# The last four modulation parts of a two-block layer: from TensorE products to ScalarE products and GpSimd additions

## The chip, the cores and the metric

The kernel runs on one core of one Trainium2 chip, in float32 throughout, as one launch. The metric is the device time of an execution in microseconds (us).

## What is computed

The reference is a transformer layer in two blocks for 512 tokens of width 1024. The first block is steered by a conditioning vector `c` of 1024 numbers. Its activated form is multiplied by a matrix of 1024 x 6144, and the product is cut into six parts of 1024:

```python
sc = jax.nn.silu(c)
shift1, scale1, gate1, shift2, scale2, gate2 = jnp.split(sc @ w_mod[l] + b_mod[l], 6, axis=-1)
h = modulate(rms_norm(x, norm1_g[l]), shift1, scale1)
y, yc = token_mixer(h, hc, P, last)
x = x + gate1[:, None, :] * y
```

The first two parts are needed before anything else and are made at the start. The last four (`gate1`, `shift2`, `scale2`, `gate2`) are needed only after the token mixer. The token mixer holds, among others, an attention of 8 heads, 512 queries and 768 keys (512 latent, 256 context): scores, softmax, weighted sum of the values.

## The kernel before, in words

The engines' programs are written out by hand, stage by stage. Each stage is a block with one queue of instructions for each engine, and semaphores order them across engines. A queue runs strictly in order: what stands behind a waiting instruction waits as well.

Weights come from HBM as chunks of 1 MB (128 partitions x 4 x 512 float32) through a ring of four slots. The sync engine (SP) issues the transfer of chunk k once the semaphore `used` has counted k - 3 chunks (`Ring.issue_until`, L87).

**The attention stage** (`attention_stage`, called by `latent_attention_stage`) walks over 32 steps, one for each head and each tile of 128 queries, with a tail of three. In step `a` the engines do this, in the order of their queues:

- TensorE: the scores of step `a` (L1397, 128 x 768 into two PSUM banks, after the exponential of step a - 2), then what `beside` asks for, then six transposes of the softmax of step a - 2 (L1407), and, when a - 3 is the last tile of a head, that head's product with the values (L263, six matmuls). The last falls in every fourth step, from step 6.
- VectorE: what `beside` asks for, the row maximum of step `a` (L1450), the scaled and negated maximum (L1456), the reciprocal of the row sum of step a - 1 (L1461), the normalisation of step a - 1, in SBUF (L1463), and the copy of the transposes of step a - 2 out of PSUM (L1471).
- ScalarE: the exponential of step `a` with its row sum (L1427), then what `beside` asks for, and every fourth step the copy of a head's output (L1436).
- GpSimd: two subtractions for the next stage (`Split.low`, L130). They wait for ScalarE's copies in steps 29 and 31 (`Split.high`, L124).

**The modulation** rides beside this as the class `LaterMods`. Its 4096 columns are eight groups of 512, and each group is two chunks of 512 rows, so 16 chunks. For a group TensorE uses steps 4g and 4g + 1 for the products (`mod_products`, L316: for each of four tiles of 128 rows a matmul whose stationary operand is a 128 x 32 piece of the activated `c` and whose moving operand is a 128 x 512 piece of the chunk, each to its own 32 partitions of one PSUM bank). In step 4g + 2 ScalarE copies the bank to SBUF (L463). In step 4g + 3 TensorE sums over the partitions and turns the row into columns (`mod_turn`, L323: four matmuls with the row as the stationary operand). At the head of step 4g + 4 VectorE adds the bias `b_mod` (L473). The next group's first products wait for that addition. `used` is counted by TensorE behind the products of a chunk.

A float32 matmul shows as two records in the trace, so four matmuls are "x8".

Of the kernel before, what the change touches and what calls it, by code (L numbers as in the profile page):

```python
# [10 lines left out]
ACT = mybir.ActivationFunctionType  # L11
AX = mybir.AxisListType

P = 128
# [7 lines left out]
HALF = 512  # L22
# [9 lines left out]
VEC_AT = {}  # L32
# [16 lines left out]
class Ring:  # L49


    def __init__(self, nc, ctx):
        self.slots = [ctx.enter_context(nc.sbuf_tensor(f"weights{i}", [P, 4 * HALF], F32)) for i in range(RING)]
        self.arrived = [ctx.enter_context(nc.semaphore(f"arrived{i}")) for i in range(RING)]
        self.used = ctx.enter_context(nc.semaphore("used"))
        self.plan = []
        self.issued = 0
# [33 lines left out]
class Split:  # L91
# [25 lines left out]
    def high(self, K, act, n):  # L117
        if n is None:
            return
        r, i = self.ring, self.order[n]  # L120
        act.wait_ge(r.arrived[n % RING], r.arrival(n))
        if i >= self.slots:
            act.wait_ge(self.spent, i - self.slots + 1)
        act.activation(flat(self.part(K, n, 0)), flat(r.view(n)), ACT.Copy).then_inc(self.hi_done, 1)  # L124
# [8 lines left out]
    def wait(self, pe, n):  # L133
        pe.wait_ge(self.ready, self.order[n] + 1)
# [98 lines left out]
def chunk_products(K, pe, split, n, out, pairs, kt, start, stop, release=False, before=None):  # L233

    hi, lo = split.part(K, n, 0), split.part(K, n, 1)
    for k in range(kt):
        if before:
            before(k)
        l_hi, l_lo, r_hi, r_lo = pairs(hi, lo, k)
        ins = pe.matmul(out, l_hi, r_hi, start=(start and k == 0), stop=False)  # L240
        if release and k == 0:
            ins.then_inc(K.ring.used, 1)
        pe.matmul(out, l_hi, r_lo, start=False, stop=False)  # L243
        ins = pe.matmul(out, l_lo, r_hi, start=False, stop=(stop and k == kt - 1))  # L244
    return ins
# [14 lines left out]
def accumulate(pe, out, pairs):  # L260

    for n, (l, r) in enumerate(pairs):
        last = pe.matmul(out, l, r, start=(n == 0), stop=(n == len(pairs) - 1))  # L263
    return last
# [22 lines left out]
def arrived(K, pe, n, count=2):  # L287

    for k in range(n, n + count):
        pe.wait_ge(K.ring.arrived[k % RING], K.ring.arrival(k))  # L290
# [7 lines left out]
def router_loads(K):  # L298

    w, b, upto, slot_no = router_views(K)  # L300
    T = K.T
    return [(w, T["router_w"].rearrange("(t p) e -> p t e", p=P)), (b, T["router_b"].broadcast_to([P, NEXP])),
            (upto, T["k_upto"]), (slot_no, T["k_slot_no"])]
# [9 lines left out]
def mod_products(K, pe, h, w, bank):  # L313

    for k in range(4):
        ins = pe.matmul(K.ps[32 * k:32 * k + 32, bank, :], K.sc[:, h * 4 + k, :], w[:, k, :], start=(h == 0),  # L316
                        stop=(h == 1))
    return ins


def mod_turn(K, pe, rows, bank, at):
    for c in range(4):
        ins = pe.matmul(K.ps[:, bank, at + 2 * c:at + 2 * c + 2], rows[:, c * P:(c + 1) * P], K.both, start=True,  # L323
                        stop=True)
    return ins


def mod_stage(K):
# [4 lines left out]
    n0 = r.first("mod")  # L333
    GROUPS = 4
    sc, rows = K.sc, K.at(64, 2, HALF)
    x_stats = NormStats(K, signals[0:4], K.xT, S, K.at(96, KD, S), K.rstd_x, 3)
    c_stats = NormStats(K, signals[4:8], K.hcT, NCTX, K.at(112, KD, NCTX), K.rstd_c, 4)
    with K.nc.Block() as block:
        @block.sync
        def _(sp):  # L340
# [6 lines left out]
            sp.dma_start(K.hcT, T["ctxT"].rearrange("(t p) n -> p t n", p=P)).then_inc(ctx_in, 16)  # L347
            r.issue_until(sp, n0 + 2 * GROUPS)
            for dst, src in router_loads(K):
                sp.dma_start(dst, src).then_inc(inputs_in, 16)  # L350
            r.issue_until(sp, n0 + 2 * GROUPS + RING)
            sp.wait_ge(inputs_in, 64)

        @block.scalar
        def _(act):
            act.wait_ge(loaded, 16)
            act.wait_ge(zeroed, 1)
            act.activation(sc[:, :, 0], K.vecs[:, VEC_AT["c"]:VEC_AT["c"] + 8], ACT.Silu).then_inc(act_ready, 1)
            act.activation(sc[:, :, 1], K.vecs[:, VEC_AT["c_ctx"]:VEC_AT["c_ctx"] + 8], ACT.Silu)\
                .then_inc(act_ready, 1)  # L360
            for g in range(GROUPS):
                act.wait_ge(r.used, n0 + 2 * g + 2)
                if g == 1:
                    act.wait_ge(modded, 1)
                if g >= 2:
                    act.wait_ge(turned, g - 1)
                act.activation(rows[:, g % 2, :], K.ps[:, 1 + g % 2, :], ACT.Copy).then_inc(rows_copied, 1)
                if g == 0:
                    act.wait_ge(x_in, 16)
                    for t in range(KD):  # L370
                        x_stats.square(act, t)
                    act.wait_ge(ctx_in, 16)
                    for t in range(KD):
                        c_stats.square(act, t)
                if g == 1:
                    x_stats.root(act)
                if g == 2:
                    c_stats.root(act)

        @block.tensor  # L380
        def _(pe):
# [3 lines left out]
            def turn(g):  # L385
                pe.wait_ge(rows_copied, g + 1)
                mod_turn(K, pe, rows[:, g % 2, :], 0, 8 * g).then_inc(turned, 1)

            for g in range(GROUPS):
                if g >= 2:  # L390
# [11 lines left out]
                if g == 1:  # L402
                    for t in range(KD):
                        c_stats.add(pe, t)
            turn(GROUPS - 1)

# [25 lines left out]
class LaterMods:  # L432
# [3 lines left out]


    GROUPS = 8
    BANK = 7

    def __init__(self, K, signals, kb):
        self.K, self.rows = K, K.at(kb, HALF)
        self.rows_copied, self.turned, self.added = signals[:3]
        self.n0 = K.ring.first("mod2")
        self.m = K.mods[:, :].rearrange("p (j b) -> p j b", b=2)

    def pe(self, pe, a):
        K, g = self.K, a // 4
        if a % 4 < 2 and g < self.GROUPS:
            n = self.n0 + 2 * g + a % 4  # L450
            arrived(K, pe, n, 1)
            if a % 4 == 0 and g >= 1:
                pe.wait_ge(self.added, g)
            mod_products(K, pe, a % 4, K.ring.view(n), self.BANK).then_inc(K.ring.used, 1)
        if a % 4 == 3 and g < self.GROUPS:
            pe.wait_ge(self.rows_copied, g + 1)
            mod_turn(K, pe, self.rows, self.BANK, 0).then_inc(self.turned, 1)

    def act(self, act, a):
        if a % 4 == 2 and a // 4 < self.GROUPS:  # L460
            g = a // 4
            act.wait_ge(self.K.ring.used, self.n0 + 2 * g + 2)
            act.activation(self.rows, self.K.ps[:, self.BANK, :], ACT.Copy).then_inc(self.rows_copied, 1)  # L463

    def dve(self, dve, a):
        K = self.K
        if a % 4 == 0 and 1 <= a // 4 <= self.GROUPS:
            g = a // 4 - 1
            j = 16 + 4 * g
            dve.wait_ge(self.turned, g + 1)  # L470
            bm = K.vecs[:, VEC_AT["b_mod"] + j:VEC_AT["b_mod"] + j + 4]
            pv = K.ps[:, self.BANK, 0:8].rearrange("p (j b) -> p j b", b=2)
            dve.tensor_tensor(self.m[:, j:j + 4, 0], pv[:, :, 0], bm, ALU.add).then_inc(self.added, 1)  # L473
            if g == self.GROUPS - 1:
                dve.wait_ge(self.added, self.GROUPS)
                g2 = K.vecs[:, VEC_AT["norm2_g"]:VEC_AT["norm2_g"] + 8]
                dve.scalar_tensor_tensor(K.gain2, self.m[:, 32:40, 0], 1.0, g2, ALU.add, ALU.mult)\
                    .then_inc(self.added, 1)
                dve.wait_ge(self.added, self.GROUPS + 1)


def mod_col(K, part, t, b=0):
# [873 lines left out]
def attention_stage(K, heads, nk, scores, values, dest, scale, tmp, beside=None, issue=None, split=None,  # L1356
# [6 lines left out]
    beside = beside(others) if beside else None  # L1363
# [4 lines left out]
    with K.nc.Block() as block:  # L1368
        @block.gpsimd
        def _(pool):  # L1370
            if lead:
                beside.pool(pool)
            for n in first:
                split.low(K, pool, n)
# [233 lines left out]
class HiddenLayers:  # L1608
# [11 lines left out]
    def pool(self, pool):  # L1620
        T = self.K.T
        for dst, src in ((self.pos, T["k_pos"]), (self.w1, T["hy_pos_w1"]), (self.w2, T["hy_pos_w2"]),
                         (self.cols, T["hy_cols"])):
            pool.dma_start(dst, src).then_inc(self.K.loaded, 16)
# [2420 lines left out]
```

## Time and profile before

| | |
|---|---|
| device time, median of 3 runs | 2368.32 us (2364.11 to 2369.72) |
| span of the profiled execution | 2368.4 us |
| TensorE busy | 2178.0 us (92% of the span) |
| VectorE busy | 1125.5 us (48%) |
| ScalarE busy | 871.6 us (37%) |
| GpSimd busy | 552.9 us (23%) |

The page of the profile gives no time of the profiled execution beside its span; the span lies inside the range of the runs. Times inside the trace count from the span's start. The attention stage begins at 351.5 us and its last matmuls end at 492.2 us. Busy time of TensorE counts matmuls in flight, and its ends are modelled.

### The profile page before, as it was taken

Reading aid. Unit: us, or ns where it says so; the run is one execution under the profiler, and the core shown is the slowest. Engines: PE = TensorE matmul, PEld = TensorE weight load, DVE = VectorE, ACT = ScalarE, POOL = GpSimd, SP = SyncE. Lnnn points to the kernel's source line nnn. Section 1 sums busy time; section 2 is a strip of 40 time slices with the busy share of each in tenths; the row PEclk is TensorE's granted clock in tenths of the full one; section 3 lists DMA queues with packets and bytes.
Section 4 is the critical chain, followed back from the end, with each engine's and each line's share of the span. In section 5 each row is a group of like instructions: output and inputs, shape, how many; then the busy total and the mean of one; then the engine's idle time right before and its main releaser. Section 6 shows DMA issues by size and latency. Waiting matters only on the chain. (4 is left out here: it accounts for less than half of the span.)

```text
span 2368.4 us, 23692 instructions
## 1 busy us (share of the span) xinstructions
PE 2178.0 (92%) x9468; PEld 1638.1 (69%) x9468; DVE 1125.5 (48%) x1447; ACT 871.6 (37%) x1124; POOL 552.9 (23%) x176
## 2 busy tenths in 40 slices
PE   6999999999879999879999979899799988999997
PEld 3767855565348887767777747687388876887885
DVE  3344446735772234348888656405722245223223
ACT  4431223324223222337777636624422223211211
POOL 1320110031004344010000013430244432543440
PEclk9995899999989999879999989999899999999999
DMA  6232124421013232269999942331023232322210
GB/s 236 89 106 111 47 70 142 143 76 61 0 36 125 80 107 98 72 231 346 372 387 380 345 139 84 98 90 45 1 89 98 89 107 89 107 90 88 91 51 36
DMA packets 174702, 299.15 MB, mean 126 GB/s; under 512 B 8927, under 2 KB 66474, under 8 KB 174600
## 3 DMA queue, kind: packets, MB, share of 16 engines
q1 hardware_dynamic: 169256, 279.40, 34.6%
q0 software_dynamic: 3040, 9.93, 1.2%
q10 hardware_dynamic: 2304, 8.39, 0.9%
q8 instruction: 72, 1.18, 0.2%
q14 instruction: 30, 0.25, 0.0%
HBM read 274.57 MB, written 23.13 MB: 126 GB/s over the span
## 5 line engine op out<-in xcount | busy, mean ns | idle before, releaser
L130 POOL TENSOR_TENSOR region<-weights,region 128x2048 fp32r<-128x2048 f32 (+2 forms) x94 | 365.7, 3892 | 958.7 <-ACT region L124 774.6
L240 PE MATMUL ps<-region 128*128 128x512 f32 (+1 forms) x1336 | 535.9, 401 | 41.8 <-DVE region L2259 11.8
L244 PE MATMUL ps<-region 128*128 128x512 f32 (+1 forms) x1336 | 521.1, 390 | 0.0
L243 PE MATMUL ps<-region 128*128 128x512 f32 (+1 forms) x1336 | 520.9, 390 | 0.0
L240 PEld LDWEIGHTS ps<-region 128*128 128x128 f32 x1336 | 260.1, 195 | 109.0 <-issue 22.6
L243 PEld LDWEIGHTS ps<-region 128*128 128x128 f32 x1336 | 260.1, 195 | 55.0 <-issue 6.5
L244 PEld LDWEIGHTS ps<-region 128*128 128x128 f32 x1336 | 259.3, 194 | 50.8
L124 ACT ACTIVATE region<-weights 128x2048 fp32r<-128x2048 f32 (+2 forms) x98 | 158.6, 1622 | 291.4 <-PE ps L244 246.3
L2788 DVE TENSOR_TENSOR region<-weights,region 128x2048 fp32r<-128x2048 f32 x92 | 209.4, 2288 | 67.9 <-ACT region L2712 67.8
L2712 ACT ACTIVATE region<-weights 128x2048 fp32r<-128x2048 f32 x92 | 176.2, 1918 | 86.9 <-DMA weights<-moe_w_up 30.8
L281 PE MATMUL ps<-region 128*128 128x512 f32 x480 | 192.0, 400 | 6.8 <-DVE region L3689 4.1
L3530 POOL TENSOR_TENSOR region<-weights,region 128x2048 fp32r<-128x2048 f32 x30 | 143.0, 4780 | 226.4 <-ACT region L3642 178.2
L283 PE MATMUL ps<-region 128*128 128x512 f32 x480 | 187.0, 390 | 0.0
L282 PE MATMUL ps<-region 128*128 128x512 f32 x480 | 186.9, 389 | 0.0
L2627 PE MATMUL ps<-region 128*128 128x512 f32 x384 | 154.3, 402 | 24.6 <-PEq L2345 12.5
L2277 DVE TENSOR_TENSOR region<-ps,region 128x512 f32<-128x512 f32 x48 | 33.1, 690 | 260.5 <-PE ps L244 260.5
L2628 PE MATMUL ps<-region 128*128 128x512 f32 x384 | 150.9, 393 | 0.0
L2629 PE MATMUL ps<-region 128*128 128x512 f32 x384 | 150.9, 393 | 0.0
L281 PEld LDWEIGHTS ps<-region 128*128 128x128 f32 x480 | 90.2, 188 | 29.9 <-DVE region L3693 6.0
L3697 DVE TENSOR_TENSOR region<-ps,region 128x512 f32<-128x512 f32 x64 | 44.3, 692 | 128.6 <-PE ps L283 128.6
L3642 ACT ACTIVATE region<-weights 128x2048 fp32r<-128x2048 f32 x32 | 60.3, 1910 | 122.0 <-PE ps L3618 118.1
L2627 PEld LDWEIGHTS ps<-region 128*128 128x128 f32 x384 | 73.0, 190 | 43.9 <-issue 26.0
(409 smaller groups left out, 2863.3 us busy)
## 6 DMA issues: line engine op xcount, KB each, us to landing
weights<-w_in SPq DMA_DIRECT2D x54, 1024.0 KB, 5.4
weights<-moe_w_gate SPq DMA_DIRECT2D x32, 1024.0 KB, 7.6
weights<-moe_w_up SPq DMA_DIRECT2D x32, 1024.0 KB, 8.8
weights<-moe_w_down SPq DMA_DIRECT2D x32, 1024.0 KB, 7.1
weights<-w_mod SPq DMA_DIRECT2D x24, 1024.0 KB, 5.3
weights<-w_mlp_in SPq DMA_DIRECT2D x16, 1024.0 KB, 5.3
weights<-w_mlp_out SPq DMA_DIRECT2D x16, 1024.0 KB, 5.0
h_slots<-region SPq DMA_DIRECT2D x16, 512.0 KB
```

The lines of the kernel that those rows point to most:

```text
L124: act.activation(flat(self.part(K, n, 0)), flat(r.view(n)), ACT.Copy).then_inc(self.hi_done, 1)
L130: eng.tensor_tensor(flat(self.part(K, n, 1)), flat(self.ring.view(n)), flat(self.part(K, n, 0)).bitcast(F32), ALU.subtract).then_inc(self. ...
L240: ins = pe.matmul(out, l_hi, r_hi, start=(start and k == 0), stop=False)
L243: pe.matmul(out, l_hi, r_lo, start=False, stop=False)
L244: ins = pe.matmul(out, l_lo, r_hi, start=False, stop=(stop and k == kt - 1))
L281: pe.matmul(out, w_hi, x_hi, start=(n == 0), stop=False)
L282: pe.matmul(out, w_hi, x_lo, start=False, stop=False)
L283: last = pe.matmul(out, w_lo, x_hi, start=False, stop=(n == len(triples) - 1))
L2627: pe.matmul(K.ps[:, bank, :], x_hi[:, x, :], w_hi[:, k, :], start=(start and k == 0), stop=False)
L2628: pe.matmul(K.ps[:, bank, :], x_hi[:, x, :], w_lo[:, k, :], start=False, stop=False)
L2712: act.activation(flat(part(c, 0)), r.slots[n % RING][:, :], ACT.Copy).then_inc(hi_done, 1)
L2788: dve.tensor_tensor(flat(part(c, 1)), r.slots[n % RING][:, :], flat(part(c, 0)).bitcast(F32), ALU.subtract).then_inc(r.used, 1)
```

## The change

ScalarE multiplies each 128 x 512 piece of a chunk by the matching column of the activated `c`, one number for each partition (64 such copies, spread evenly over steps 0 to 27: 64a/28 to 64(a + 1)/28). The four products of a chunk go into one buffer, `prod`. GpSimd adds the first two of them to the last two (128 x 1024), which frees `prod` and counts `used`. After the second chunk of a group it adds the two half sums (128 x 1024) and then the two remaining halves (128 x 512). TensorE multiplies that 128 x 512 sum, as the stationary operand, with a column of ones, which sums over partitions and turns in one (four matmuls). This is done in step 4g + 5 - g//2, that is in steps 5, 9, 12, 16, 19, 23, 26 and 30, behind the scores and ahead of the transposes. VectorE adds the bias at the head of the step after. The last of the ScalarE copies of the groups fall in steps 3, 6, 10, 13, 17, 20, 24 and 27. The products on TensorE and the copies of the PSUM bank are gone. GpSimd's additions stand ahead of its two subtractions for the next stage. The other user of `attention_stage` calls `beside.pool` as before.

```diff
     GROUPS = 8
+    STEPS = 28
     BANK = 7
...
+        self.prod, self.half = K.at(48, 4, HALF), [K.at(64 + 4 * h, 2, HALF) for h in range(2)]
...
+    def turn_step(g):
+
+        return 4 * g + 5 - g // 2
+
+    def act(self, act, a):
+        K = self.K
+        for i in range(64 * a // self.STEPS, 64 * (a + 1) // self.STEPS) if a < self.STEPS else ():
+            c, k = i // 4, i % 4
+            if k == 0:
+                arrived(K, act, self.n0 + c, 1)
+                if c >= 1:
+                    act.wait_ge(K.ring.used, self.n0 + c)
+            act.activation(self.prod[:, k, :], K.ring.view(self.n0 + c)[:, k, :], ACT.Copy,
+                           scale=K.sc[:, 4 * (c % 2) + k, 0:1]).then_inc(self.scaled, 1)
+
+    def pool(self, pool):
+        used = self.K.ring.used
+        for c in range(2 * self.GROUPS):
+            g, h = c // 2, c % 2
+            pool.wait_ge(self.scaled, 4 * c + 4)
+            if h == 0 and g >= 1:
+                pool.wait_ge(self.summed, g)
+            pool.tensor_tensor(self.half[h], self.prod[:, 0:2, :], self.prod[:, 2:4, :], ALU.add).then_inc(used, 1)
+            if h == 1:
+                pool.wait_ge(used, self.n0 + c + 1)
+                pool.tensor_tensor(self.half[0], self.half[0], self.half[1], ALU.add).then_inc(self.joined, 1)
+                pool.wait_ge(self.joined, g + 1)
+                if g >= 1:
+                    pool.wait_ge(self.turned, g)
+                pool.tensor_tensor(self.sums, self.half[0][:, 0, :], self.half[0][:, 1, :], ALU.add)\
+                    .then_inc(self.summed, 1)
+
     def pe(self, pe, a):
-        K, g = self.K, a // 4
-        if a % 4 < 2 and g < self.GROUPS:
-            n = self.n0 + 2 * g + a % 4
-            arrived(K, pe, n, 1)
-            if a % 4 == 0 and g >= 1:
-                pe.wait_ge(self.added, g)
-            mod_products(K, pe, a % 4, K.ring.view(n), self.BANK).then_inc(K.ring.used, 1)
-        if a % 4 == 3 and g < self.GROUPS:
-            pe.wait_ge(self.rows_copied, g + 1)
-            mod_turn(K, pe, self.rows, self.BANK, 0).then_inc(self.turned, 1)
...
+        K = self.K
+        for g in range(self.GROUPS):
+            if a == self.turn_step(g):
+                pe.wait_ge(self.summed, g + 1)
+                if g >= 1:
+                    pe.wait_ge(self.added, g)
+                for c in range(4):
+                    ins = pe.matmul(K.ps[:, self.BANK, c:c + 1], self.sums[:, c * P:(c + 1) * P], K.ones[:, 0:1],
+                                    start=True, stop=True)
+                ins.then_inc(self.turned, 1)
...
         @block.gpsimd
         def _(pool):
-            if lead:
+            if beside:
                 beside.pool(pool)
```

## Rows read from the trace of the kernel before

**Rows 1.** Busy time by stretch of the span, with granted clock and DMA share.

```profile
core 0: us, PE busy (x) PEld busy (x) DVE busy (x) ACT busy (x) POOL busy (x), PEclk, DMA share, GB/s
351.50:478.00 126.50, 124.35 (x580) 66.25 (x581) 86.41 (x159) 44.68 (x79) 4.52 (x1) 0.99 0.40 134
...
482.80:486.20 3.40, 2.35 (x5) 1.05 (x4) 0.96 (x1) 0.00 (x0) 3.07 (x1) 0.50 0.00 0
```

**Rows 2.** TensorE in order of time, one period of four steps: start, duration, operation.

```profile
412.94 1.46 PE L1397 MATMUL ps<-region 128*128 128x512 f32 x4
...
414.60 1.06 PE L316 MATMUL ps<-weights,silu_c 128*32 128x512 f32 x8 [0.21 <-DVE mods L473]
...
416.31 1.46 PE L1397 MATMUL ps<-region 128*128 128x512 f32 x4
...
419.40 1.46 PE L1397 MATMUL ps<-region 128*128 128x512 f32 x4
420.71 0.85 PE L1407 MATMUL ps<-ident,region 128*128 128x128 f32 x6
421.39 5.32 PE L263 MATMUL ps<-region 128*128 128x512 f32 x12
426.54 1.45 PE L1397 MATMUL ps<-region 128*128 128x512 f32 x4
...
429.33 1.46 PE L1397 MATMUL ps<-region 128*128 128x512 f32 x4
```

**Rows 3.** VectorE and ScalarE in order of time, around one step.

```profile
412.90 0.62 DVE L1463 TENSOR_SCALAR region<-region 128x768 f32<-128x768 f32 x1
...
413.44 0.95 DVE L1471 COPY region<-ps 128x768 f32<-128x768 f32 x1
...
414.30 0.15 DVE L473 TENSOR_TENSOR mods<-ps,vec_cols 128x4 f32<-128x4 f32 x1
414.43 0.96 DVE L1450 TENSOR_REDUCE region<-ps 128x1 f32<-128x768 f32 x1
...
415.43 0.16 DVE L1456 SCALAR_TENSOR_TENSOR region<-region 128x1 f32<-128x1 f32 x1
415.50 0.15 DVE L1461 RECIPROCAL region<-region 128x1 f32<-128x1 f32 x1
...
415.62 0.99 ACT L1427 ACTIVATE region<-ps,region 128x768 f32<-128x768 f32 x1 [1.71 <-DVE region L1456]
415.69 0.62 DVE L1463 TENSOR_SCALAR region<-region 128x768 f32<-128x768 f32 x1
...
416.51 0.19 ACT L1427 ACTIVATION_READ_ACCUMULATOR region<-ps,region 128x1 f32 x1
```

**Rows 4.** ScalarE in order of time, eight copies with a per-partition operand, later stage.

```profile
994.97 5.36 ACT L554 ACTIVATE region<-region,mods 128x512 f32<-128x512 f32 x8 [0.24 <-DVE region L529]
```

**Rows 5.** GpSimd: one subtraction of 128x1024 by itself; the group of 128x512.

```profile
67.28 2.36 POOL L130 TENSOR_TENSOR region<-weights,region 128x1024 fp32r<-128x1024 f32 x1 [4.85 <-ACT region L124]
...
L130 POOL TENSOR_TENSOR region<-weights,region 128x512 fp32r<-128x512 f32 x6 | 8.1, 1359 | 62.2 <-ACT region L124 62.2
```

**Rows 6.** GpSimd and VectorE at the same time, in order of time, two places.

```profile
317.83 4.87 POOL L130 TENSOR_TENSOR region<-weights,region 128x2048 fp32r<-128x2048 f32 x1 [11.41 <-ACT region L124]
...
318.19 5.06 DVE L814 TENSOR_TENSOR region<-region 128x512 f32<-128x512 f32 x1
...
471.13 4.52 POOL L130 TENSOR_TENSOR region<-weights,region 128x2048 fp32r<-128x2048 f32 x1 [148.43 <-ACT region L124]
...
471.34 4.73 DVE L1463 TENSOR_SCALAR region<-region 128x768 f32<-128x768 f32 x1
```

**Rows 7.** TensorE in order of time, end of the attention stage.

```profile
482.10 1.32 PE L1407 MATMUL ps<-ident,region 128*128 128x128 f32 x6 [1.15 <-DVE region L1471]
...
484.46 7.72 PE L263 MATMUL ps<-region 128*128 128x512 f32 x12 [1.05 <-DVE region L1471]
```

**Rows 8.** DMA issues of modulation chunks in this stage: count, size, median us to landing.

```profile
weights<-w_mod SPq DMA_DIRECT2D x13, 1024.0 KB, 5.1
```

More of the change, by code:

```diff
@@ L438 @@
     GROUPS = 8
+    STEPS = 28
     BANK = 7
     def __init__(self, K, signals, kb):
-        self.K, self.rows = K, K.at(kb, HALF)
-        self.rows_copied, self.turned, self.added = signals[:3]
+        self.K, self.sums = K, K.at(kb, HALF)
+        self.scaled, self.joined, self.summed, self.turned, self.added = signals[:5]
+        self.prod, self.half = K.at(48, 4, HALF), [K.at(64 + 4 * h, 2, HALF) for h in range(2)]
         self.n0 = K.ring.first("mod2")
         self.m = K.mods[:, :].rearrange("p (j b) -> p j b", b=2)
-    def pe(self, pe, a):
-        K, g = self.K, a // 4
-        if a % 4 < 2 and g < self.GROUPS:
-            n = self.n0 + 2 * g + a % 4
-            arrived(K, pe, n, 1)
-            if a % 4 == 0 and g >= 1:
-                pe.wait_ge(self.added, g)
-            mod_products(K, pe, a % 4, K.ring.view(n), self.BANK).then_inc(K.ring.used, 1)
-        if a % 4 == 3 and g < self.GROUPS:
-            pe.wait_ge(self.rows_copied, g + 1)
-            mod_turn(K, pe, self.rows, self.BANK, 0).then_inc(self.turned, 1)
@@ L459, in act @@
[L459 to L463, printed above, removed]
+    @staticmethod
+    def turn_step(g):
[10 more added lines that the diff above has]
+                           scale=K.sc[:, 4 * (c % 2) + k, 0:1]).then_inc(self.scaled, 1)
@@ L465, in dve @@
     def dve(self, dve, a):
         K = self.K
[L467 to L479, printed above, removed]
+        for g in range(self.GROUPS):
+            if a == self.turn_step(g) + 1:
+                j = 16 + 4 * g
+                dve.wait_ge(self.turned, g + 1)
+                bm = K.vecs[:, VEC_AT["b_mod"] + j:VEC_AT["b_mod"] + j + 4]
+                dve.tensor_tensor(self.m[:, j:j + 4, 0], K.ps[:, self.BANK, 0:4], bm, ALU.add).then_inc(self.added, 1)
+                if g == self.GROUPS - 1:
+                    dve.wait_ge(self.added, self.GROUPS)
+                    g2 = K.vecs[:, VEC_AT["norm2_g"]:VEC_AT["norm2_g"] + 8]
+                    dve.scalar_tensor_tensor(K.gain2, self.m[:, 32:40, 0], 1.0, g2, ALU.add, ALU.mult)\
+                        .then_inc(self.added, 1)
+                    dve.wait_ge(self.added, self.GROUPS + 1)
```

## The prediction

> **What bounds the kernel now.** I first read the busy table by stretches. In the attention stage TensorE works 124.35 of the first 126.50 us while VectorE works 86.41, ScalarE 44.68 and GpSimd 4.52 [rows 1]. So the stage is TensorE's, and what TensorE loses there comes off the span as long as no other queue steps in. Next, TensorE's order of time, one period of four steps [rows 2]: scores start at 412.94, 416.31, 419.40, 426.54 and 429.33, so the steps last 3.37, 3.09, 7.14 and 2.79 us, 16.39 together. The first two hold the modulation products (the first also a 0.21 us wait for VectorE's addition), the third the value products of a head, the fourth the turn. A step without extras is scores (419.40 to 420.71, 1.31) and transposes (to 421.39, 0.68), 1.99 together; the value products take 5.15 until the next scores; the turn 2.79 - 1.99 = 0.80. Third, one step of VectorE and ScalarE [rows 3]: from start to start the maximum takes 1.00 (414.43 to 415.43), the scaled maximum 0.07, the reciprocal 0.19, the normalisation 0.54 (412.90 to 413.44), the copy 0.86 (to 414.30): **2.66 us** in which VectorE waits for nobody. It is under the 3.09 and 3.37 of the product steps, so it is hidden now; over 1.99 it will not be.
>
> **What the change removes.** Sixteen chunks of products leave TensorE. Per group the two steps shrink from 3.37 + 3.09 to 2 x 1.99, that is 2.48, in eight groups 19.8 us. It can't all be kept: three short steps would take TensorE 3 x 1.99 + 0.80 = 6.77, but VectorE needs 3 x 2.66 + 0.13 for the modulation's addition (414.30 to 414.43) = 8.11. With the 7.14 step a period becomes 15.25 instead of 16.39: **-9.1 us** for eight. The turn keeps its matmuls with one column for two; I count no difference. ScalarE's eight PSUM copies go too; they were off the path.
>
> **What it adds to ScalarE.** Sixty-four scaled copies of 128x512. A copy of that size with a per-partition operand runs at 5.36 / 8 = 0.67 us [rows 4], and a step holds 64/28 of them, 1.53 us. From the start of the exponential to the end of its accumulator read is 1.08 (415.62 to 416.70) [rows 3]; 2.61 a step, just inside 2.66, so the copies alone cost nothing. If the cover were gone, each would put 0.67 in front of the next exponential. But they carry waits. The products have one buffer, so the first copy of chunk c waits until GpSimd has added chunk c-1. Chunk borders fall inside the steps 3, 5, 10, 12, 17, 19, 24 and 26. There ScalarE stands for one GpSimd addition, with the next exponential queued behind it, and VectorE's reciprocal and TensorE's transposes wait for that. Such a step lasts 1.08 + 1.53 + 2.36 = 4.97, 2.3 over 2.66. In steps 10 and 26 the value products hide it, and 3, 5 and 24 lie in waits counted next; that leaves three: **+6.9 us** (ends: 0, and 13.8 if all six pay).
>
> **What it adds to GpSimd.** Per group three additions of 128x1024 and one of 128x512. The first takes 2.36 undisturbed, the second 1.36 [rows 5]. Only the additions of the second chunk, 2.36 + 2.36 + 1.36 = 6.08, follow the last copy. The turn needs their result. For group 0 the last copy is in step 3: scores start, exponential and read end 3.76 later (412.94 to 416.70), two copies bring 5.10, the additions 11.18. TensorE reaches turn 0 in step 5, two steps later, at 2 x 2.66 + 1.31 = 6.63: it stands **4.5 us**, with transposes, value products and VectorE's queue behind. Group 6 (copies in 24, turn in 26, before that step's value products) has the same geometry, 4.5. Group 7 (27 to 30) has three copies and three steps: 5.77 + 6.08 - 9.29 = 2.6. In the others a 7.14 step lies between; groups 2 and 4 (10 to 12, 17 to 19) then have no slack left, groups 1, 3 and 5 some. Sum **+11.6 us** (ends: 0, and 18.7 if one more addition gets in the way of each).
>
> **The port between GpSimd and VectorE** is the step I weigh most. The normalisation, 0.62 long by itself [rows 3], took 4.73 when it met a GpSimd addition: GpSimd 471.13 to 475.65, VectorE 471.34 to 476.07. An addition with two SBUF inputs (L814) took 5.06 beside one of 4.87 [rows 6]. It is not shared; VectorE stands until GpSimd ends. Before, the stage had two GpSimd operations; now 24 x 2.36 + 8 x 1.36 = 67.5 us of them, within 28 steps of about 7 x 15.25 + 11.6 + 6.9 = 125 us: the port is held 54% of the time, and the mean rest of an operation is 1.10 us ((24 x 2.36² + 8 x 1.36²) / (2 x 67.5)). VectorE asks in each step, scaled maximum and normalisation 0.26 us apart, so mostly once: 28 x 0.54 x 1.10 = 16.6. A quarter of the steps have value products, where VectorE idles over 4 us: **+12.5 us** (ends: 0; 25 if both requests are met by different additions). No row shows the 128x1 scaled maximum (L1456) meeting GpSimd; the ends are free and wholly held, and I take held, as it reads two SBUF operands like L814. Free, the exponential would escape and I would count half, 6.
>
> The Trainium skill, page "SBUF — State Buffer", section "Who interferes with whom", says a VectorE instruction with two SBUF inputs contends with a GpSimd instruction that reads SBUF, and that one outside the two-port modes with at most one such input does not. By that rule the scaled maximum is held and the sum above stands; by the free reading it would be about 6 us less. The trace agrees for L814 (5.06 beside 4.87); for a 128x1 operand no run here shows it.
>
> **The clock.** At the end of the stage TensorE had two gaps of 1.15 and 1.05 us around one set of transposes; it was at 0.50 of its clock (1.2 GHz) from 482.80 to 486.20 [rows 1], transposes took 1.32 for 0.85 and value products 7.72 for 5.32 [rows 7, 2]. Those two cost 2.9 us. The three stalls before turns 0, 6 and 7 are longer gaps. Each costs at least that 2.9 and, if all up to the end of the next value products is at 1.2 GHz, 1.31 + 2 x 0.68 + 0.80 + 5.15 = 8.6. Between them I take the middle, 5.75, since nothing is nearer: **+17.2 us** (ends 8.7 and 25.9).
>
> **What I cost at nothing.** SP issues a chunk when slot use is counted, now by GpSimd a few us later; a chunk lands in 5.1 us [rows 8] and four slots span seven steps. GpSimd's two later subtractions (L130) queue behind its additions, which end by step 29, when the first is due.
>
> **Sum:** -9.1 + 6.9 + 11.6 + 12.5 + 17.2 = +39.1 us, on the profiled execution's span of 2368.4 us, which is also the median of the runs (2368.32; nothing has to be corrected): 2407.5, given as **2408 us**.
>
> **The rivals.** (1) No clock loss: the gaps are broken by enough work. For it: TensorE idled 0.2 us in each period of the first stretch and kept 0.99; against: the stage's own end. -9.1 + 6.9 + 11.6 + 12.5 = +21.9, 2390 us. (2) TensorE stays the bound and the time falls: place, turns 0, 6 and 7; price, the 9.1 gained. It decides when the sums reach the turns within 6.63 us of the scores of their step and VectorE's requests fall between GpSimd's operations, so that under 2 us of all waits is exposed. For it: GpSimd's 67.5 us fit into the stage; against: the 6.08 chain and the 4.73. 2359 us. (3) Only the turns stall: -9.1 + 11.6, 2371 us, no change that can be told. (4) The clock falls in each of seven value-product periods, as port waits spread the gaps: 21.9 + 7 x 8.6 = +82, 2450 us. Against: the first 7.72 was under twice 5.32, so long products bring the clock back.
>
> **How the numbers follow.** Forecast 0.60, (1) 0.18, (2) 0.10, (3) 0.06, (4) 0.06. About 0.3%, 7 us, is what a measurement of this kernel can tell. Faster is (2): 0.10; same is (3) and an edge of (1): 0.08; slower the rest: 0.82. The range holds the forecast with its ends, and (1): 2378 to 2430; the ends of all terms at once (+74) are not needed for 8 in 10, and (2), (3) and (4) are left out.
>
> **What would show it.** Normalisations (L1463) with a mean well over 0.75 and single ones near 2.5 to 3; TensorE idle for 4 us or more before turn 0 and turn 6; ScalarE idle inside steps 12, 17 and 19; clock slices under 0.9 in the stage; the stage some 39 us longer, all else equal. Wrong it would be if TensorE stays above 95% busy there, if normalisations keep 0.62 beside GpSimd, or if the clock stays at 1.00.

## The result and the profile after

The median went from 2366.91 us (2364.11 to 2369.72, 4 runs) to 2397.77 us (2389.68 to 2406.07, 4 runs): ratio 1.0123 [1.009, 1.0157], about 29 us slower. (A ratio here is an estimate with a 95% interval and not the quotient of the two medians, which lie 30.9 us apart.) Forecast were 2408 and a range of 2378 to 2430.

The profiled execution after took 2406.07 us, the longest of the four, with a span of 2404.3 against 2368.4. In what follows "the stage" goes from the start of the attention stage's first scores to the start of the next stage's first matmul (L240): 351.5 to 493.29 before, 141.8 us; 351.6 to 517.10 after, **165.5 us, 23.7 more**. Behind that point all kernels of this study run the same code; it took 1875.1 us before and 1887.2 here, but 1871.4 to 1884.1 in the single profiles of the other twelve kernels, so most of these 12 us can be scatter. The stage is what is explained below. It is read from one profiled execution of each kernel, so differences of 1 or 2 us between stages carry little. Most ratios come out some us above their stage (here 29 for 23.7); where those come from was not followed.

Lines after L470 stand 28 higher than before: the scaled maximum is L1484, the normalisation L1491, the copy of the transposes L1499, scores L1425, transposes L1435, exponential L1455. New are ScalarE's scaled copies (L462), GpSimd's additions (L472, L475, L479) and TensorE's turn (L490). The table by stretches, the row that answers to the first of [rows 1] (PE, PEld, DVE, ACT, POOL busy, granted clock, DMA share, GB/s):

```profile
351.50:478.00 126.50, 100.95 (x382) 61.33 (x383) 90.38 (x138) 70.70 (x121) 61.26 (x29) 0.89 0.37 118
```

TensorE worked 124.35 of these 126.50 us before and works 100.95 now. No engine took its place by busy time: VectorE, the busiest behind it, shows 90.38 of 126.50. A bound must be sought in waits. Groups of VectorE and ScalarE in the stage, first two of the kernel before, then three of the kernel after (count, then busy us, mean ns, then idle time ahead):

```profile
L1463 DVE TENSOR_SCALAR region<-region 128x768 f32<-128x768 f32 x32 | 24.0, 749 | 1.1
...
L1456 DVE SCALAR_TENSOR_TENSOR region<-region 128x1 f32<-128x1 f32 x32 | 5.1, 159 | 1.1
```

```profile
L462 ACT ACTIVATE region<-weights,silu_c 128x512 f32<-128x512 f32 x64 | 42.9, 712 | 25.1 <-POOL region L472 25.1
...
L1491 DVE TENSOR_SCALAR region<-region 128x768 f32<-128x768 f32 x32 | 30.5, 952 | 1.1
...
L1484 DVE SCALAR_TENSOR_TENSOR region<-region 128x1 f32<-128x1 f32 x32 | 21.7, 678 | 1.1
```

The scaled maximum takes 678 ns in the mean for 159, the normalisation 952 for 749; undisturbed it takes 620, and before it was held once, for 4.73 us [rows 6]. VectorE does nothing new: it stands inside these two. GpSimd and VectorE in order of time show where (start, us):

```profile
411.12 2.35 POOL L472 TENSOR_TENSOR region<-region 128x1024 f32<-128x1024 f32 x1 [4.15 <-ACT region L462]
...
426.12 2.34 POOL L472 TENSOR_TENSOR region<-region 128x1024 f32<-128x1024 f32 x1 [2.55 <-ACT region L462]
```

```profile
411.87 1.60 DVE L1484 SCALAR_TENSOR_TENSOR region<-region 128x1 f32<-128x1 f32 x1
...
426.19 2.29 DVE L1484 SCALAR_TENSOR_TENSOR region<-region 128x1 f32<-128x1 f32 x1
```

The additions end at 413.47 and 428.46; the two scaled maxima that began inside them end at 413.47 and 428.48, one element per partition each. The Trainium skill, page "SBUF — State Buffer", section "Who interferes with whom", holds that any VectorE instruction with two SBUF inputs contends with a GpSimd instruction that reads SBUF; for a 128x1 operand, which no run showed before, the trace now agrees (678 ns for 159).

The waits in the stage (us in total, times, longest), and TensorE in order of time around the three late turns:

```profile
ACT region L462 <- POOL region L472: 25.1, 11, 2.8
PEld ps L1435 <- DVE region L1491: 18.9, 10, 3.1
PE ps L1435 <- DVE region L1499: 18.0, 15, 2.7
...
PE ps L490 <- POOL region L479: 14.7, 4, 6.0
```

```profile
372.00 1.87 PE L490 MATMUL ps<-ones,region 128*128 128x1 f32 x8 [6.05 <-POOL region L479]
373.73 1.52 PE L1435 MATMUL ps<-ident,region 128*128 128x128 f32 x6
...
377.73 5.32 PE L263 MATMUL ps<-region 128*128 128x512 f32 x12
...
388.99 0.84 PE L1435 MATMUL ps<-ident,region 128*128 128x128 f32 x6 [2.71 <-DVE region L1499]
...
394.61 2.64 PE L1425 MATMUL ps<-region 128*128 128x512 f32 x4
...
470.92 1.87 PE L490 MATMUL ps<-ones,region 128*128 128x1 f32 x8 [4.89 <-POOL region L479]
472.65 1.52 PE L1435 MATMUL ps<-ident,region 128*128 128x128 f32 x6
473.96 6.08 PE L263 MATMUL ps<-region 128*128 128x512 f32 x12
...
492.14 1.50 PE L490 MATMUL ps<-ones,region 128*128 128x1 f32 x8 [3.08 <-POOL region L479]
...
494.81 7.59 PE L263 MATMUL ps<-region 128*128 128x512 f32 x12
...
510.58 5.42 PE L263 MATMUL ps<-region 128*128 128x512 f32 x12 [1.05 <-DVE region L1499]
517.10 0.47 PE L240 MATMUL ps<-region 128*128 128x512 f32 x1 [1.10 <-PEq L1396]
```

So there are four candidates for 23.7 us: TensorE's 14.7 us before the turns, VectorE's holds, ScalarE's 25.1 us for its single product buffer, and the slow stretches of TensorE behind the turns (transposes 1.52 for 0.85, value products 6.08 and 7.59 for 5.32). A slow stretch also follows a wait for VectorE alone: behind the 2.71 us at 388.99 the scores of 394.61 take 2.64 for 1.46. None of the stage's waits of 0.4 us or more is for a transfer.

### The profile page after: what moved, and what is told of

It is laid out like the page before. It is cut to its first block and busy times, and to the rows that moved or that the text cites. A ratio compares the mean times of both kernels' runs of the same rounds, so it can differ in the third digit from the quotient of the medians.

```text
span 2404.3 us, 23553 instructions
## 1 busy us (share of the span) xinstructions
PE 2178.5 (91%) x9340; PEld 1648.2 (69%) x9340; DVE 1146.9 (48%) x1447; ACT 906.1 (38%) x1180; POOL 621.0 (26%) x208
## 5 line engine op out<-in xcount | busy, mean ns | idle before, releaser
L240 PE MATMUL ps<-region 128*128 128x512 f32 (+1 forms) x1336 | 535.8, 401 | 41.7 <-DVE region L2287 11.8
L240 PEld LDWEIGHTS ps<-region 128*128 128x128 f32 x1336 | 260.1, 195 | 109.1 <-issue 22.6
L2740 ACT ACTIVATE region<-weights 128x2048 fp32r<-128x2048 f32 x92 | 176.2, 1917 | 88.1 <-DMA weights<-moe_w_up 30.5
L2655 PE MATMUL ps<-region 128*128 128x512 f32 x384 | 155.6, 405 | 24.4 <-PEq L2373 12.6
```

What stands on the lines that cost most here:

```text
L2655: pe.matmul(K.ps[:, bank, :], x_hi[:, x, :], w_hi[:, k, :], start=(start and k == 0), stop=False)
L2740: act.activation(flat(part(c, 0)), r.slots[n % RING][:, :], ACT.Copy).then_inc(hi_done, 1)
```

## The experiments

Where the expectations use letters: A is the lateness of the turns; B is the holding of VectorE, of which the turns' waits are only where it shows; C is both, each able to stand in for the other; D is the single product buffer. Times are compared with the kernel before on the same chip (medians 2364.43 to 2367.6 us). The expectations of 1 to 4 measure the stage to the end of its last value products, 1.1 us less than it is measured here.

**1. Turns later.** The kernel after, each turn one or two steps later:

```diff
-        return 4 * g + 5 - g // 2
+        return (7, 11, 13, 17, 21, 24, 28, 32)[g]
```

> The changed kernel with its turns later: steps 7, 11, 13, 17, 21, 24, 28 and 32 instead of 5, 9, 12, 16, 19, 23, 26 and 30. Its stage lasts 164.5 us (first scores to the end of the last value products), the stage before 140.7. Theory A (late turns are most of the loss): TensorE's waits before the turns, 14.7 us in its trace, go, and with them some 8 us at 1.2 GHz: stage 140 to 146 us, whole time 18 to 24 us under the changed kernel. Theory B (GpSimd holding VectorE and ScalarE is the loss, and the turn waits only show it): the waits move to the transposes, stage 152 to 165 us, whole time less than 12 us under it.

Measured: 2387.8 us (2385.41 to 2393.7), ratio 1.0096 [1.0065, 1.0128]; the stage 163.0. In the groups of its profile (idle time ahead last) the turns wait no more, and the transposes wait instead:

```profile
L1435 PE MATMUL ps<-ident,region 128*128 128x128 f32 x192 | 28.3, 286 | 28.1 <-DVE region L1499 27.5 <-DVE region L1491 0.5
...
L1484 DVE SCALAR_TENSOR_TENSOR region<-region 128x1 f32<-128x1 f32 x32 | 23.1, 720 | 1.1
...
L490 PE MATMUL ps<-ones,region 128*128 128x1 f32 x64 | 7.6, 240 | 0.0
```

14.7 us of waits vanish and the stage gains 2.5: the waits for VectorE's copies went from 18.0 to 27.5. The lateness by itself is not what the change costs.

**2. Tiny additions.** The kernel after with every addition on 8 columns of 512 (one of the three is shown) and the sums cleared once, all else as it is:

```diff
-            pool.tensor_tensor(self.half[h], self.prod[:, 0:2, :], self.prod[:, 2:4, :], ALU.add).then_inc(used, 1)
+            pool.tensor_tensor(self.half[h][:, :, 0:8], self.prod[:, 0:2, 0:8], self.prod[:, 2:4, 0:8], ALU.add)\
+                .then_inc(used, 1)
```

> The changed kernel with all GpSimd additions cut to 8 columns of each 512 (the modulation's last four parts are left almost uncomputed). ScalarE's 64 copies, all waits and TensorE's turns stay. My prediction priced this as the bare gain with VectorE as the new bound: 9.1 us under the stage before, about 132 us (130 to 135), whole time 6 to 11 us under the kernel before. If ScalarE's copies cost time by themselves, the stage stays over 138 us. If the products removed from TensorE are kept in full (no VectorE bound), 121 us.

Measured: 2362.2 us (2356.32 to 2371.38), ratio 0.9992 [0.9974, 1.001]; the stage 134.4, 7.4 under before. Its first scores and the next stage's first matmul, and its groups of VectorE:

```profile
344.05 4.38 PE L1428 MATMUL ps<-region 128*128 128x512 f32 x8 [2.42 <-PEq L647]
...
478.48 0.47 PE L240 MATMUL ps<-region 128*128 128x512 f32 x1 [1.10 <-PEq L1399]
```

```profile
L1494 DVE TENSOR_SCALAR region<-region 128x768 f32<-128x768 f32 x32 | 19.8, 620 | 1.1
...
L1487 DVE SCALAR_TENSOR_TENSOR region<-region 128x1 f32<-128x1 f32 x32 | 5.1, 160 | 1.1
```

All holds are gone with the additions' length, and the turns are in time. ScalarE's 64 copies are all still there, so they cost nothing that shows. So the whole loss sits in how long GpSimd takes. In this form 7.4 us of the stage is all that there was to win; the whole time was expected 6 to 11 us under the kernel before and can't be told from it.

**3. The scaled maximum freed.** As an operation with one SBUF tensor; the normalisation in place with a view of 3 x 256, meant to keep it off the shared port.

```diff
-                        dve.scalar_tensor_tensor(st[:, 1, a:a + 1], st[:, 0, a:a + 1], -1.0, scales[:, a:a + 1],
...
+                        dve.tensor_scalar(st[:, 1, a:a + 1], st[:, 0, a:a + 1], scales[:, a:a + 1], -1.0,
...
```

> The changed kernel with VectorE kept off the port: the scaled maximum as a tensor_scalar with one tensor input, and the normalisation written through a view of 3 x 256 from a view of 768, which should take it out of its fast mode (0.95 us in place of 0.62). Theory B (port): L1484 back to 0.16 us, the normalisation never over 1.0 us beside GpSimd; the stage loses 12 to 20 us of its 164.5 and gives back up to 8 for the slower normalisation: 148 to 158 us. Theory A (turns alone): nothing won, 164 to 172 us. If the view does not change the mode, normalisations of up to 3 us remain.

Measured: 2396.71 us (2393.88 to 2400.15), ratio 1.0142 [1.011, 1.0175]; the stage 167.4. Its groups of VectorE:

```profile
L1492 DVE TENSOR_SCALAR region<-region 128x768 f32<-128x768 f32 x32 | 30.5, 954 | 1.1
...
L1484 DVE TENSOR_SCALAR region<-region 128x1 f32<-128x1 f32 x32 | 6.9, 214 | 1.1
```

The maximum is free (214 ns), the view did nothing (954 as in 952), the turns still wait 15.1 us, and nothing is won: with the turns late, 15 us less of holding (6.9 for 21.7) gain nothing.

**4. The same two forms in the kernel before.**

> The kernel before with the same two VectorE forms, the control for the one above. VectorE's step grows from 2.66 to 2.99 us, still under TensorE's product steps of 3.09 and 3.37: stage 140.7 to 143 us, whole time within 0.2% of before. If VectorE's step is more exposed than that, up to 8 us more.

Measured: 2373.15 us (2364.48 to 2378.18), ratio 1.0019 [0.9998, 1.004]; the stage 143.4. The view leaves the normalisation as it was here too (24.0 us in all), so this is no control for a slower one; the 55 ns more of each scaled maximum (214 for 159) go with 1.6 us more.

**5. The port freed.** The scaled maximum as in 3, and the normalisation written to a buffer of its own in blocks of 256 that lie 260 apart (the product buffer moved to make room; there ScalarE writes it as fp32r, and in step 29 it first waits until every chunk is added; so here and in 6, 7, 11 and 12). The transposes read the new buffer:

```diff
+    Pn = None if scales is None else K.at(48, 2, 3, 260)
...
-                    dve.tensor_scalar(Pb[:, b % 3, :], Pb[:, b % 3, :], st[:, 3, b:b + 1], None, ALU.mult)\
-                        .then_inc(normed, 1)
+                    dve.tensor_scalar(Pb[:, b % 3, :] if Pn is None else Pn[:, b % 2, :, 0:256], Pb[:, b % 3, :],
+                                      st[:, 3, b:b + 1], None, ALU.mult).then_inc(normed, 1)
```

> The changed kernel with VectorE off GpSimd's port in earnest: the scaled maximum as in e3, and the normalisation written to a buffer of its own whose rows are three blocks of 256 with a gap (so that its output is laid out unlike its input); the products move to another place, rounded on the way. Stage from the first scores to the first matmul of the next stage: before 141.8 us, changed 165.5. Theory C (late sums and the port are two faces of the same GpSimd time; each alone leaves most of the loss): the normalisation has one length, about 0.95 us, the turn waits of 14 us stay, stage 153 to 162 us. Theory D (ScalarE waiting 25 us for its single product buffer sets the pace): 160 to 167 us. If the port alone is the loss: 140 to 147 us.

Measured: 2383.97 us (2381.91 to 2386.91), ratio 1.0081 [1.0055, 1.0106]; the stage 161.3. Its groups of VectorE and of the turns:

```profile
L1497 DVE TENSOR_SCALAR region<-region 128x768 f32<-128x768 f32 x32 | 32.4, 1012 | 1.1
...
L493 PE MATMUL ps<-ones,region 128*128 128x1 f32 x64 | 8.9, 260 | 12.1 <-POOL region L482 12.1
```

A normalisation in this form takes 1.01 us, each one, and GpSimd no longer matters to it. The turns still wait 12.1 us.

**6. Port freed and turns later** (5 with the edit of 1).

> e5 and e1 together: VectorE off the port and turns in steps 7, 11, 13, 17, 21, 24, 28, 32. Theory C: with both gone the stage falls to 138 to 150 us, far more than e1 (163.0) and e5 each. Theory D: ScalarE's waits stay, stage over 155 us.

Measured: 2374.8 us (2370.03 to 2381.7), ratio 1.0044 [1.0028, 1.0061]; the stage 148.1. The edit that was worth 2.5 us in experiment 1 is worth 13.3 here.

**7. Port freed, turns later, four product buffers.**

```diff
-                if c >= 1:
-                    act.wait_ge(K.ring.used, self.n0 + c)
+                if c >= 4:
+                    act.wait_ge(K.ring.used, self.n0 + c - 3)
```

> e6 with four product buffers in place of one, so that ScalarE never waits for an addition. Theory C: little more than e6, stage 134 to 144 us, whole time between 8 us under and 3 us over the kernel before. Theory D: this is the one that brings the gain, at least 12 us under e6.

Measured: 2375.64 us (2370.18 to 2379.75), ratio 1.0044 [1.0031, 1.0058]; the stage 145.9, 2.2 under 6 and above the 134 to 144 expected; the time is no better than 6. If the buffers count at all, it is only with holds and lateness gone.

**8. The kernel before with the two forms of 5.**

> The kernel before with the two VectorE forms of e5, the control. The normalisation has about 0.95 us, VectorE's step 2.99 us, under TensorE's product steps: stage 142 to 146 us, whole time 0 to 4 us over before.

Measured: 2376.58 us (2373.2 to 2383.35), ratio 1.0047 [1.0024, 1.007]; the stage 148.8. Its group of the normalisation:

```profile
L1466 DVE TENSOR_SCALAR region<-region 128x768 f32<-128x768 f32 x32 | 32.4, 1012 | 1.1
```

Without any addition beside it the normalisation takes the same 1012 ns, so in 5 to 7 nothing was held. The slower forms cost 7.0 us by themselves, more than the 142 to 146 expected: VectorE's step was thought to be hidden under TensorE's product steps. It is not quite, as TensorE's waits for VectorE show, first in the kernel before and then here (us in total, times, longest):

```profile
PE ps L1407 <- DVE region L1471: 2.6, 2, 1.4
...
PE ps L316 <- DVE mods L473: 1.2, 6, 0.2
```

```profile
PE ps L1410 <- DVE region L1474: 5.4, 9, 1.9
PE ps L316 <- DVE mods L473: 4.5, 7, 0.7
```

This kernel is the measure for 6 and 7: they stand within 3 us of it. With holds and lateness both gone, nothing is left of the change's loss.

**9. TensorE kept busy before the late turns.** The kernel after with matmuls nobody reads ahead of turns 0, 6 and 7:

```diff
+                for _ in range({0: 13, 6: 10, 7: 6}.get(g, 0)):
+                    pe.matmul(K.ps[:, self.BANK, 16:512], K.ones[:, :], K.xT[:, 0, 0:496], start=True, stop=True)
                 pe.wait_ge(self.summed, g + 1)
```

> The kernel after, with matmuls nobody reads (13, 10 and 6 of 128x496) ahead of turns 0, 6 and 7, where TensorE would stand idle waiting for the sums. Clock theory (the fall to 1.2 GHz behind those waits costs some 10 us of the stage): the granted clock of 351 to 478 us rises from 0.89 towards 0.97, the stage from the first scores to the next stage's first matmul goes from 165.5 to about 155-158 us and the time falls by 8-10 us. Rival (the clock only fills time in which the rows wait for VectorE anyway): the clock rises but the stage stays at 162-167 us and the time within 3 us of the kernel after. Second rival (the filler overruns the sums and is itself late): turn waits gone, stage 166-172 us.

Measured: 2398.16 us (2391.64 to 2403.81), ratio 1.0137 [1.0097, 1.0178]; the stage 165.5, as without them. The table by stretches, TensorE in order of time, and GpSimd's last additions in order of time:

```profile
351.00:478.00 127.00, 110.96 (x426) 63.58 (x427) 90.35 (x138) 70.56 (x121) 61.36 (x29) 0.97 0.37 118
```

```profile
365.17 10.97 PE L487 MATMUL ps<-region,ones 128*128 128x496 f32 x26
375.98 0.95 PE L492 MATMUL ps<-ones,region 128*128 128x1 f32 x8
...
474.26 0.95 PE L492 MATMUL ps<-ones,region 128*128 128x1 f32 x8
...
475.75 5.32 PE L263 MATMUL ps<-region 128*128 128x512 f32 x12
...
494.90 0.95 PE L492 MATMUL ps<-ones,region 128*128 128x1 f32 x8
...
496.40 5.32 PE L263 MATMUL ps<-region 128*128 128x512 f32 x12
```

```profile
369.88 1.47 POOL L479 TENSOR_TENSOR region<-region 128x512 f32<-128x512 f32 x1
...
469.50 1.47 POOL L479 TENSOR_TENSOR region<-region 128x512 f32<-128x512 f32 x1
...
491.66 1.47 POOL L479 TENSOR_TENSOR region<-region 128x512 f32<-128x512 f32 x1
```

I had sized the filler wrongly: a matmul of 128x496 is two records of some 0.42 us (26 for 13), and it ran past the sums, which were ready at 371.35, 470.97 and 493.13, by 4.6 + 3.3 + 1.8 = 9.7 us. The clock was kept (0.97 for 0.89), and from the turn to the end of the next value products TensorE took 8.81, 6.81 and 6.82 us for 11.05, 9.12 and 10.26: 8.0 us less. The two would about cancel. So the clock's price behind the turns is up to 8 us; whether the stage would gain that if the filler fitted is open. By its numbers the first rival came true (the clock rises, the stage stays), but with the filler late it isn't shown. It does hold at one place without a filler: from 384 to 400 us the granted clock is 1.00 here and 0.79 in the kernel after, and yet TensorE goes from the transposes of 388.99 to the next value products in 8.76 us there and in 8.11 here, because here it waits for VectorE a second time, for 2.50 us.

**10. The additions alone.** The kernel before, TensorE's products left where they were, with the same 32 additions on GpSimd over buffers nobody else reads, one behind each chunk that TensorE has finished and the other two behind every second chunk:

```diff
+        for c in range(2 * self.GROUPS):
+            pool.wait_ge(K.ring.used, self.n0 + c + 1)
+            pool.tensor_tensor(half[c % 2], prod[:, 0:2, :], prod[:, 2:4, :], ALU.add).then_inc(self.spare, 1)
...
```

> The kernel before, with the same 32 additions on GpSimd (16 of 128x1024, 8 joins, 8 of 512) over buffers nobody writes or reads, one pair per weight chunk that TensorE has finished; TensorE keeps its products, nothing waits for the additions. Port theory (the additions hold VectorE's scaled max and normalisation): scaled max 600-700 ns instead of 159, normalisation about 950 ns with some at 2.7 us, stage 152-163 us against 141.8, time +10 to +20 us. Rival (the holds cost only together with the late turns): the same holds on VectorE, but the stage at 142-147 us and the time within 5 us of the kernel before. Rival (GpSimd's own output reaching TensorE is what costs, no hold): 159 and 620 ns as before and 142 us.

Measured: 2389.44 us (2387.59 to 2397.26), ratio 1.0112 [1.0073, 1.0151]; the stage 162.5, 20.7 over before. Its groups of VectorE, and in order of time one meeting of GpSimd and VectorE:

```profile
L1480 DVE TENSOR_SCALAR region<-region 128x768 f32<-128x768 f32 x32 | 44.8, 1399 | 1.1
...
L1473 DVE SCALAR_TENSOR_TENSOR region<-region 128x1 f32<-128x1 f32 x32 | 8.7, 273 | 1.1
```

```profile
414.29 2.35 POOL L453 TENSOR_TENSOR region<-region 128x1024 f32<-128x1024 f32 x1 [0.34 <-PE ps L316]
```

```profile
414.48 2.58 DVE L1480 TENSOR_SCALAR region<-region 128x768 f32<-128x768 f32 x1
```

No engine waits for these additions, and yet they cost almost as much as the whole change does. The stage was as the port theory expected, the split of the holds was not: the scaled maximum has 273 ns for 600 to 700, the normalisation 1399 for about 950. Here the normalisation is the one that meets the additions, in the kernel after it is mostly the scaled maximum.

**11. Four product buffers alone** (the edit of 7 on the kernel after).

> The kernel after with four product buffers in place of one, nothing else. Single-buffer theory (ScalarE's 25 us of waits for GpSimd inside the steps make its softmax late): those waits go from 25.1 us to near 0 and the stage from 165.5 to 155 us or less, time -8 us or more. Rival (the waits are hidden behind VectorE and the turns): waits near 0, stage 161-167 us, time within 4 us of the kernel after.

Measured: 2396.1 us (2394.07 to 2396.91), ratio 1.013 [1.0097, 1.0164]; the stage 165.8. In the group of ScalarE's copies the waits (last number) are gone, and nothing came of it:

```profile
L464 ACT ACTIVATE region<-weights,silu_c 128x512 fp32r<-128x512 f32 x64 | 41.9, 710 | 0.0
```

**12. Scaled maximum freed, turns later, four buffers,** the normalisation left in place.

> The kernel after with the scaled max as a one-input operation, the turns two steps later, and four product buffers; the normalisation stays in place and may be held. If a held normalisation costs no more than the unheld slower form (952 against 1012 ns in the mean): stage 144-150 us as with all three, time 2370-2377. If the single long holds (up to 2.7 us) cost by their place in the chain: stage 153-160 us, time 2380-2388. A gain over the kernel before (stage below 139 us) would need the holds to fall wholly into idle time.

Measured: 2376.08 us (2373.91 to 2383.36), ratio 1.0053 [1.0037, 1.0069]; the stage 151.2, between the two cases expected. The group of the normalisation, which is still held:

```profile
L1494 DVE TENSOR_SCALAR region<-region 128x768 f32<-128x768 f32 x32 | 33.9, 1058 | 1.1
```

**All together.** "VectorE" is the busy time of the 32 scaled maxima and 32 normalisations of the stage, holds included, from the groups of each profile (before: 5.1 + 24.0).

| kernel | VectorE, us | stage, us |
|---|---|---|
| 2, tiny additions | 24.9 | 134.4 |
| before | 29.1 | 141.8 |
| 4, before, two forms | 30.8 | 143.4 |
| 8, before, slower forms | 39.2 | 148.8 |
| 6, port freed, turns later | 39.3 | 148.1 |
| 7, the same, four buffers | 39.3 | 145.9 |
| 12, maximum freed, turns later | 40.8 | 151.2 |
| 10, before with additions | 53.5 | 162.5 |
| 1, turns later | 53.5 | 163.0 |
| **turns late:** 3 | 37.4 | 167.4 |
| 5 | 39.2 | 161.3 |
| after | 52.2 | 165.5 |
| 9 (behind the filler) | 52.3 | 165.5 |
| 11 | 55.3 | 165.8 |

In the nine kernels whose turns are in time, the stage follows VectorE's time nearly one for one: 28.6 us more for 28.6, from the first row to experiment 1. Experiments 10 and 1 even agree to 0.5 us, though TensorE keeps its sixteen chunks of products in the one and has none in the other. Where the turns are late, the stage is 161 to 167 whatever VectorE does. So the holds and the late turns are not two terms of a sum. Above experiment 2's 134.4 the holds alone give 28.6 us (1); the late turns are worth 13.3 with the port free (5 against 6); both together give 31.1 (the kernel after) and not 41.9. That fits C of the theories and rules out the turns alone (1), the holds alone (3, 5) and the product buffer (11). Why they overlap is argued: while TensorE stands before a turn, VectorE works off its delay, and the waits for VectorE's copies were 9.5 us shorter with the turn waits than without (18.0 and 27.5).

No version here beats the kernel before. The most that any form here gives is the 7.4 us of experiment 2, which leaves most of the sums out and whose ratio can't be told from 1.

## Why the prediction was right, and where it was not

The sign, and the mechanisms by their places, were right; the sum of +39.1 us was too large by 10 on the median, and its terms were mis-sized in both directions. That the time still came out inside the range is in part luck, as these misses offset each other.

- **The removal, -9.1.** Experiment 2 gives -7.4. The reason given, VectorE's step as the next floor, is what the table shows; with VectorE held, the removal is worth nothing (10 against 1). But the step was not as hidden before as "it is hidden now" says: 10.1 us more of VectorE made the stage 7.0 longer with TensorE's products still in place (8).
- **ScalarE's single buffer, +6.9.** The waits are there, in all eight steps named and in three more, 25.1 us in all with 2.8 the longest; taking them all away changed the stage by 0.3 us (11). The step that failed is "that leaves three" which pay. The lower end, 0, was right.
- **The late turns, +11.6.** Turns 0, 6 and 7 as forecast, with 6.05, 4.89 and 3.08 for 4.5, 4.5 and 2.6, and 0.72 at one more. But the prediction added this term to the port's. It is worth 13.3 with the port free (5 to 6) and 2.5 with the port held (1).
- **The port, +12.5.** Too low. Alone it costs 20.7 (10). VectorE's time in the two operations rose from 29.1 us to 52.2, by 23.1 for the 16.6 reckoned. The sentence that failed is "so mostly once": both operations were held, the 25 given as the far end. And the quarter taken off for the idle time around the value products did not show: 28.6 us more of VectorE gave 28.6 us of stage. Taking the scaled maximum as held was right; the 6 us that the prediction set on its being free were not there with the turns late (3), while with later turns and four buffers the kernel with it free is 11.8 us under experiment 1 (12).
- **The clock, +17.2.** Too high. It fell as said, to 0.89 in the stretch. But TensorE was back sooner than "the middle": value products behind the turns took 5.32, 6.08 and 7.59, and turn to their end is 8.0 us above the full-speed times of 9, not 17.2. And taking these waits away, with the clock behind them, gained 2.5 us while VectorE was held (1). The tail gave 2.3 back: its value products took 5.42 for the 7.72 of [rows 7].

Of the signs to look for, all but the last came: normalisations at 952 ns, 4 us and more ahead of turns 0 and 6, ScalarE idle inside its steps, the clock under 0.9. The stage grew by 23.7 and not by 39. The step that failed above all is thus the sum itself: waits that end in the same queue were added. The pieces as measured one by one, -7.4 + 13.3 + 20.7, do give +26.6, near the 23.7, but only because two misses offset each other: removal and holds together are +21.2 (1) and not +13.3, and the late turns with their clock add 2.5 to that and not 13.3. Of the rivals, "no clock loss" (2390) came a little nearer to 2397.77 than the forecast, and the clock's price is the term least settled.

## What to carry to other kernels

Work handed to an idle GpSimd was paid for by VectorE, whose short operations share its port, even where nobody waited for GpSimd's result (20.7 us in 10): run such work alone, with no reader, before pricing the rest. Delays that fall on one queue need not add up (31.1 us here for 28.6 and 13.3), so take away two at once before calling either harmless. Freeing one held operation can be worth nothing while another cause stands at the same height.

## What the runs showed of the hardware that was not expected

- An operation on one element per partition can be the most held of all: 2.29 us for 0.16 beside an addition of 2.34, and 3.84 beside the next stage's subtraction of 4.51 (GpSimd from 492.05, VectorE from 492.73, in the kernel after).
- Which operation is held changed with the moment at which the additions begin: 678 and 952 ns (scaled maximum, normalisation) in the kernel after, 273 and 1399 with the additions started by TensorE's progress (10), for nearly the same sum, 52.2 and 53.5 us.
- An in-place normalisation with a 3 x 256 view of an unbroken row is held just the same (954 ns); in blocks of 256 that lie 260 apart it takes 1012 ns with and without additions beside it. The slower form costs 12.6 us of VectorE in the stage (32.4 for 19.8), the holds on the faster one 10.7 (30.5 for 19.8) in the kernel after: escaping the port was no gain by itself.
